# Prompt attention in a hybrid decoder step: values as the stationary operand for two heads at once, and the softmax scale inside the turning of the probabilities

## What was changed

The turning of the probabilities becomes a multiplication: the block of probabilities stays the stationary operand, and what moves is no longer the identity but a diagonal matrix with the reciprocal row sums of the step (`turned_scale`), so what comes out is turned and already normalised. VectorE makes that diagonal with the reciprocal at the start of its step, from the identity (128 x 128), ahead of the scores of step n, and tells TensorE by a new semaphore `p_scale`, for which the turning now waits in place of `p_exp`.

The product is done once for two heads, in odd steps: the values of a block and a head (128 x 64) are the stationary operand, the turned probabilities (128 x 128) move. The first head's result goes to partitions 0 to 63 of bank 4, the second's to 64 to 127, so channels lie on partitions, as `mixT` wants them. Hence the turn of the output (L1432) and the scaling of `ot` (L1326) are gone, ScalarE copies bank 4 straight to `mixT` in even steps, and the output has no number in `order23` any more.

```diff
-        ot = sb("ot", [P, 2, P])
+        turned_scale = sb("turned_scale", [P, 2, P])
...
-            if 3 <= n < N + 3 and steps[n - 3][1] % 2:
-                order23.append(("o", n - 3))
...
 # ScalarE
                         i, h = steps[n - 3]
-                        k = turn23[("o", n - 3)]
-                        e.wait_ge(p_tr, k)
-                        e.copy(m.mixT[:, 2 + h // 2, i * P:i * P + P], ps[:, 2 + k % 2, 0:P]).then_inc(p_to, 1)
+                        e.wait_ge(p_pv, (n - 3) // 2 + 1)
+                        e.copy(m.mixT[:, 2 + h // 2, i * P:i * P + P], ps[:, 4, 0:P]).then_inc(p_oo, 1)
...
                             if g == 0 and n >= 4:
-                                e.wait_ge(p_pv, n - 3)
+                                e.wait_ge(p_pv, (n - 4) // 2 + 1)
...
 # VectorE, start of step n
+                    if 2 <= n < N + 2:
+
+                        k = n - 2
+                        e.wait_ge(p_exp, k + 1)
+                        e.reciprocal(rinv[:, k % 4:k % 4 + 1], rsum[:, k % 4:k % 4 + 1])
+                        e.drain()
+                        if k >= 2:
+                            e.wait_ge(p_tr, last_of(k - 2))
+                        e.tensor_scalar(turned_scale[:, k % 2, :], m.ident[:], rinv[:, k % 4:k % 4 + 1], None, ALU.mult).then_inc(p_scale, 1)
...
 # VectorE, end of step n
-                        e.wait_ge(p_exp, k + 1)
-                        e.reciprocal(rinv[:, k % 4:k % 4 + 1], rsum[:, k % 4:k % 4 + 1])
-                        e.drain()
...
-                        e.wait_ge(p_pv, k + 1)
...
-                        e.tensor_scalar(ot[:, k // 2 % 2, k % 2 * HD:k % 2 * HD + HD], ps[:, 4, k % 2 * HD:k % 2 * HD + HD],
-                                        rinv[:, k % 4:k % 4 + 1], None, ALU.mult).then_inc(p_oo, 1)
...
 # TensorE
-                    if 3 <= n < N + 3 and steps[n - 3][1] % 2:
-                        k = turn23[("o", n - 3)]
-                        e.wait_ge(p_oo, n - 2)
-                        if k >= 3:
-                            e.wait_ge(p_to, k - 2)
-                        e.transpose(ps[:, 2 + k % 2, 0:P], ot[:, (n - 3) // 2 % 2, :], m.ident[:]).then_inc(p_tr, 1)
                     if 2 <= n < N + 2:
                         i, h = steps[n - 2]
-                        e.wait_ge(p_exp, n - 1)
+                        e.wait_ge(p_scale, n - 1)
...
-                                mm = e.transpose(ps[:, 2 + k % 2, (a - 4 * g) * P:(a - 4 * g + 1) * P], sc[(n - 2) % 4][:, a * P:a * P + P], m.ident[:])
+                                mm = e.matmul(ps[:, 2 + k % 2, (a - 4 * g) * P:(a - 4 * g + 1) * P], sc[(n - 2) % 4][:, a * P:a * P + P],
+                                              turned_scale[:, n % 2, :], start=True, stop=True, skip_group_check=True)
...
-                    if 2 <= n < N + 2:
+                    if 2 <= n < N + 2 and n % 2:
 
                         i, h = steps[n - 2]
                         e.wait_ge(p_to, last_of(n - 2))
-                        if n >= 3:
-                            e.wait_ge(p_oo, n - 2)
+                        if n >= 5:
+                            e.wait_ge(p_oo, (n - 3) // 2)
                         for a in range(i + 1):
-                            mm = e.matmul(ps[:, 4, n % 2 * HD:n % 2 * HD + HD], pT[:, n % 2, a, :], m.V[:, a, W + h * HD:W + (h + 1) * HD],
-                                          start=(a == 0), stop=(a == i), skip_group_check=True)
+                            for j in range(2):
+                                mm = e.matmul(ps[HD * j:HD * j + HD, 4, 0:P], m.V[:, a, W + (h - 1 + j) * HD:W + (h + j) * HD], pT[:, (n - 1 + j) % 2, a, :],
+                                              start=(a == 0), stop=(a == i), skip_group_check=True)
                         mm.then_inc(p_pv, 1)
```

More of the change, by code:

```diff
@@ L1064, in fox @@
         ck_mm, ck_out, qbd_ready = (sem(n) for n in ("ck_mm", "ck_out", "qbd_ready"))
-        p_sc, p_read, p_so, p_exp, p_tr, p_to, p_pv, p_oo = (sem("fox_" + n) for n in ("sc", "read", "so", "exp", "tr", "to", "pv", "oo"))
+        p_sc, p_read, p_so, p_exp, p_scale, p_tr, p_to, p_pv, p_oo = (sem("fox_" + n) for n in ("sc", "read", "so", "exp", "scale", "tr", "to", "pv", "oo"))
         k_in, v_in = [sem(f"k_in{i}") for i in range(4)], sem("v_in")
@@ L1311, in _ @@
                             work(b)
-                    if 2 <= n < N + 2:
-                        k = n - 2
-                        i, h = steps[k]
-                        e.wait_ge(p_exp, k + 1)
-                        e.reciprocal(rinv[:, k % 4:k % 4 + 1], rsum[:, k % 4:k % 4 + 1])
-                        e.drain()
                     b = sample_at(n, 2)
@@ L1321, in _ @@
                         sample_shift(b)
-                    if 2 <= n < N + 2:
-                        e.wait_ge(p_pv, k + 1)
-                        if k >= 4:
-                            e.wait_ge(p_tr, turn23[("o", (k - 4) // 2 * 2 + 1)])
-                        e.tensor_scalar(ot[:, k // 2 % 2, k % 2 * HD:k % 2 * HD + HD], ps[:, 4, k % 2 * HD:k % 2 * HD + HD],
-                                        rinv[:, k % 4:k % 4 + 1], None, ALU.mult).then_inc(p_oo, 1)
             @block.tensor
```

## The computation

```python
SEQ, FOX_HEADS, HEAD_DIM, FOX_QBLOCK = 1024, 4, 64, 128

def fox_attend(q, cq, qpos, k_all, v_all, c_allT):
    s = jnp.einsum('bqhd,bkhd->bhqk', q, k_all).astype(F32) * (HEAD_DIM ** -0.5)
    s = s + jnp.swapaxes(cq, 1, 2)[..., None] - c_allT[:, :, None, :]
    mask = jnp.arange(k_all.shape[1])[None, :] <= qpos[:, None]
    p = jax.nn.softmax(jnp.where(mask, s, -jnp.inf), axis=-1)
    return jnp.einsum('bhqk,bkhd->bqhd', p.astype(v_all.dtype), v_all)
# prompt: one call for each block of 128 queries; k_all, v_all are the prompt's own
```

## Baseline

| what | value |
|---|---|
| time, median of 3 runs | 1368.42 us (1368.14 to 1374.72) |
| the profiled execution's own time | 1369.14 us |
| its span | 1367.2 us |
| PE busy over the span | 1137.4 us (83%) |
| DVE, ACT, POOL busy | 850.3, 550.5, 280.8 us |
| the loop over steps | about 496 to 741 us of the span |
| after it: the last sample's product and output | to about 751 us |
| mean granted TensorE clock, whole span | 0.88 |

### Its profile

One profiled execution on the slowest core, in us unless ns is written; L12 is line 12 of the kernel. 1 busy time (PEld: TensorE's weight loads), 2 busy tenths in 40 slices (PEclk: granted clock), 3 DMA queues, 4 the chain that ended last, 5 costly groups with the idle time before them and its releaser, 6 DMA issues. The chain is left out here.

```text
span 1367.2 us, 18156 instructions
## 1 busy us (share of the span) xinstructions
PE 1137.4 (83%) x6237; PEld 930.8 (68%) x6237; DVE 850.3 (62%) x1099; ACT 550.5 (40%) x667; POOL 280.8 (21%) x209
## 2 busy tenths in 40 slices
PE   0799999589367578888887799956999999999995
PEld 0579999478145145466554699846788888888884
DVE  0750499666777745555442422446888888898882
ACT  2221222132621233223232311112777777878771
POOL 3111222010700000000000000001144554454432
PEclk9999999799577558788897799865999999999998
DMA  5301111010200125554322601318899999977642
GB/s 153 98 1 32 47 47 47 16 49 0 60 1 3 44 89 173 167 151 134 118 78 62 234 32 62 139 70 316 310 387 321 327 392 392 347 236 229 199 125 42
DMA packets 98849, 195.88 MB, mean 143 GB/s; under 512 B 18523, under 2 KB 76224, under 8 KB 86476
## 3 DMA queue, kind: packets, MB, share of 16 engines
q1 hardware_dynamic: 88348, 162.81, 34.0%
q0 software_dynamic: 7776, 27.99, 7.9%
q10 hardware_dynamic: 2656, 4.19, 0.9%
HBM read 209.12 MB, written 23.89 MB: 170 GB/s over the span
## 5 line engine op out<-in xcount | busy, mean ns | idle before, releaser
L2138 PE MATMUL ps<-low,hgT_hi 128*128 128x512 f32 x352 | 139.1, 395 | 0.0
L202 PE MATMUL ps<-hT_hi,wz_hi 128*128 128x352 f32 x384 | 126.8, 330 | 0.0
L202 PE MATMUL ps<-hT_hi,wz_lo 128*128 128x352 f32 x384 | 125.1, 326 | 0.0
L202 PE MATMUL ps<-hT_lo,wz_hi 128*128 128x352 f32 x384 | 124.6, 325 | 0.0
L2057 DVE TENSOR_TENSOR low<-wg,wg_hi 128x2048 fp32r<-128x2048 f32 x44 | 100.6, 2286 | 7.2 <-PE ps L2139 6.1
L2076 DVE TENSOR_TENSOR low<-wd,wd_hi 128x2048 fp32r<-128x2048 f32 x44 | 98.9, 2284 | 3.0 <-ACT wd_hi L1990 3.0
L2067 DVE TENSOR_TENSOR low<-wu,wu_hi 128x2048 fp32r<-128x2048 f32 x44 | 98.9, 2285 | 1.2 <-ACT wu_hi L1984 1.0
L1944 POOL DMA_INDIRECT out_y_rows<-yo,scol x22 | 54.6, 2483 | 201.4 <-ACT yo L2007 180.7
L202 PE MATMUL ps<-wo_hi,mix_hi 128*128 128x256 f32 (+1 forms) x288 | 83.2, 289 | 12.1 <-DVE mix_lo L1558 12.1
L1514 POOL DMA_DIRECT2D normed_rows<-h x9 | 4.9, 542 | 424.9 <-DVE h L1595 424.9
L459 DVE SCALAR_TENSOR_TENSOR Z<-Z,tapT 128x1023 f32<-128x1023 f32 (+29 forms) x60 | 89.9, 1540 | 2.3
(11 more groups left out here) (431 smaller groups left out, 2778.8 us busy)
## 6 DMA issues: line engine op xcount, KB each, us to landing
wg<-in_exp_w_gate SPq DMA_DIRECT2D x44, 1024.0 KB
wu<-in_exp_w_up SPq DMA_DIRECT2D x44, 1024.0 KB
wd<-in_exp_w_down SPq DMA_DIRECT2D x44, 1024.0 KB
kpg<-in_cache_k SPq DMA_DIRECT2D x128, 128.0 KB, 2.0
vpg<-in_cache_v SPq DMA_DIRECT2D x128, 128.0 KB, 2.4
wz<-in_w_in SPq DMA_DIRECT2D x16, 512.0 KB, 4.2
out_y_rows<-x SPq DMA_DIRECT2D x9, 512.0 KB, 2.6
wo<-in_w_out SPq DMA_DIRECT2D x4, 1024.0 KB, 6.5
```

Source lines behind the costliest of these rows:

```text
L202: i = e.matmul(out, a, b, start=(k == n == 0), stop=(k == len(pairs) - 1 and n == 2))
L2138: e.matmul(ps[:, 2 * b + n, :], hgT_hi[:, k, :], low(b, c)[:, k - c * KC // 2, :], start=False, stop=False)
```

## Measured

The edit saved 2.4% of the run time.

The changed kernel takes 1337.78 us in the median (1332.33 to 1339.3, 4 runs), against 1368.28 us of the kernel before in runs of the same chip: a ratio of 0.976, 95% interval 0.972 to 0.980, or 30.5 us won. The profiled execution took 1332.33 us, with a span of 1330.4 us.

A forecast was written before the change was run, and what follows sets the result against it. The loop was taken as bound by TensorE's own stream plus its waits for ScalarE's copies and `maxdiag`. From 1369.1 us, -12.9 at full clock and -4 for half clock gave 1352 us, range 1338 to 1363.

The forecast's parts named there:

- the one on half clock: Loop's granted clock: 8 of the 88 us at half clock gained, worth 4 us.
- The terms in passes: TensorE's turns and product at full clock: turns as multiplications +11.9 us, product -17.0 us.
- the overlap: Product: neighbouring column halves overlap in time, 0.056 us a pass, giving -17.0 us.
- 16 waits in place of 25: TensorE's wait for ScalarE's copies before the product: gone in even steps, -7.3 us.
- The sum of them, -12.9: Loop at full clock: +11.9 - 17.0 - 7.3 - 1.5 + 1 = -12.9 us.
- The waits for the sample's maximum: TensorE's wait for `maxdiag` before spreading the maximum: falls from 11.8 to about 8 us.
- the 4.2 of the sum: Extra time of 35 turned blocks ahead of the `maxdiag` wait, swallowed by that wait: 4.2 us.
- The last round's: Step 33: the sample's turn meets ScalarE's copies, formerly hidden by the removed product: +1 us (0 to 1.5).
- VectorE's scale: Reciprocal and scale at the start of VectorE's step: counted 0, at worst +3 us.
- The clock stays up: Rival: multiplications, not transposes, raise the clock, so the whole loop could run at 2.4 GHz: 1335 us, 10%.
- Its limit by SyncE: Loop's first half: values used at 618.89 can't arrive before about 603.7, so at most 15 us won.
- The rivals on the other side: Column halves don't overlap, 1369 us, 6%; the waits move, 1361 us, 15%; clock falls for longer, 1381 us, 6%.

The follow-up runs named there:

- the filled waits: Kernel before with two more matmuls, results unused, ahead of each spread of the sample's maximum: 1348.91 us, ratio 0.989.
- the exchanged loops: Changed kernel with the product's two loops exchanged, all blocks of the first head, then of the second: 1351.71 us, ratio 0.988.
- e3: Changed kernel with the product's loops exchanged, so neighbouring instructions write the same column half: 1351.71 us, ratio 0.988.
- split queues: Changed kernel with the first five samples' values issued by GpSimd, the last three by SyncE: 1333.0 us, ratio 0.974.

## Review

### Why the prediction was wrong

*The step that failed* is the one on half clock: "I take 8 of the 88 us at half as gained, worth 4 us". Measured were 97 and 81 us before and 41 after, 48 less (53 less over whole spans). At the 0.36 to 0.39 us that the filled waits showed for each, that is 17 to 19 us where 4 stood. I had the direction from the right rows (the clock fell behind a `maxdiag` wait followed by the old product) but read one stretch of transposes after which the clock rose as proof that they hold it, and gave the change only the part that lay behind those waits. The runs showed two causes: turning by transpose, and the old product. With its column halves apart the new product has hardly less time at half than the old one (283 us against 286, both with multiplications; overlapped 274), so its part goes with the overlap, as far as four executions each tell. The turn of the output went with the old product, and no run takes it away alone; the exchanged loops, which lack it as well, speak against a large part. What counts as activity for the chip was not separated further than that.

*The terms in passes* held: 0.112 and 0.055 us a pass, the overlap (e3), 16 waits in place of 25, which fell from 16.4 to 9.1 us. The sum of them, -12.9, plus 17 to 19 for the clock and 3.4 to 7 of new waits for values (in the two profiles) make -23 to -28.5; measured is -30.5. Some 2 to 8 us are not accounted for.

*The waits for the sample's maximum* were to fall from 11.8 to about 8 us, since the longer turns lie in front of them. They hardly fell: in the same 7 pieces they take 11.1 us. But with plain transposes and the same product they take 14.9. The changed kernel, then the one with transposes:

```profile
PE ps L1378 <- DVE maxdiag L1251: 11.1, 7, 1.9
```

```profile
PE ps L1378 <- DVE maxdiag L1251: 14.9, 7, 2.5
```

So the multiplications did hide 3.8 us in these waits, close to the 4.2 of the sum. The figure of 8 us had left out what the forecast itself says further on: the output's turn, and the wait behind it (0.11 and 0.19 us in step 30), no longer stand in front of `maxdiag`, which makes the same waits longer. The rest of the rise isn't taken apart; one piece before was short (0.50 us at 640.98) where TensorE ran at half clock.

*The last round's* +1 us came (1.16 us of wait in step 33), and VectorE's scale cost nothing: 287 ns, and no wait of the turns.

*The rivals.* "The clock stays up", at 10% and 1335 us, came nearest, with part of its mechanism: multiplications did raise the clock, but the new product did so without them too, and the rise ended at 0.91 and not at 1. Its limit by SyncE came within 0.4 us of the use, but no wait stood there, so that this agreed is partly luck. The rule that the Trainium skill gives in TensorE: Matmul & The Clock Gate, Part 4: PE-mode transpose, that a transpose doesn't count as busy in the same way, agrees in direction with the run that only exchanged the turns (97 and 81 us at half to 61 and 66); that the full clock doesn't engage for transposes at all, contradict, though that stretch begins with the end of the scores. A second place of the kernel before contradicts it more clearly: from 680.86 to 684.33 TensorE did 15 transposes and nothing else, at the end of the first of these stretches, and the second one follows:

```profile
674.40:684.60 10.20, 9.93 (x34) 7.29 (x33) 4.11 (x9) 1.68 (x4) 0.00 (x0) 0.50 0.11 36
684.60:715.30 30.70, 25.64 (x183) 17.16 (x184) 15.84 (x39) 10.86 (x22) 0.00 (x0) 1.00 0.27 82
```

The Trainium skill's other rule, to issue transposes as transposes (Perfetto Trace Analysis, Optimizing Tensor Performance, Transposes), holds for the price of a block (0.11 against 0.224 us) and not for this kernel's time: the two ways of turning came out equal with the new product, and multiplying was faster with the old one and with filled waits. The rivals on the other side did not come: the columns did overlap, the wait that was removed did not come back in another place, and the clock did not fall.

### What to carry to other kernels

Where the granted clock of a stretch lies between its two levels, price each edit twice: once in passes, and once in what it does to the time at half clock, and look at which instructions precede each fall; here the second was the larger. A product with few moving columns for wide weights can be dear twice; with the narrow operand stationary and neighbouring instructions in different column halves it took half the time, and the clock was higher; with the halves apart most of both was gone. An idle engine can be worth filling: 16 useless matmuls won 19.6 us here and 9.7 in the changed kernel with split queues, but nothing in the one with transposes.

### What the runs showed of the hardware

- Two instructions with 64-wide weights in different column halves, back to back, cost 0.055 us a pass; in the same half 0.097 us.
- Turning 144 blocks by a two-pass multiplication in place of a one-pass transpose made a kernel faster (ratio 0.994, 0.990 to 0.998): over whole spans its time at half clock fell from 327 to 286 us.
- The same product in runs twice as long, with 16 waits before it and not 25, left the clock and the time where they were (327 us at half in both, ratio 0.998).
- Among 19 executions of one kernel, 1359.5 to 1379.55 us, the time rises by 0.36 us for each us at half clock.
- A stretch of 15 transposes and nothing else, at half clock, was followed by 30.7 us at 1.00.
- GpSimd issued a load of a page, with the read of its number, each 1.15 us (16 in 18 us); SyncE issued 16 such loads, whose numbers it had already read, in 7.8 us.
